# Routed experts of a decoder layer: all three products in four 32-column groups of TensorE

## What was changed

The tokens are split in three blocks of 32 (`r`), the output columns in four quarters (`q`). Each product has a 32-token block as its 32 stationary columns and writes to PSUM partitions 32q to 32q+31, so each q is one 32-column group of TensorE. Gate and up share a moving operand of 128 columns (2 products x 2 halves x 32 features). h stays in that layout through Silu and the product with up, and one VectorE block transpose turns all of it, so the TensorE transpose and its copy go. The down products write quarter rows of 256 columns, ScalarE copies 128x768 in place of 96x1024, and three indirect DMAs scatter quarter rows in place of one that scatters whole rows, with their own index table.

```diff
             def scatter(b, sem):
-                pool.indirect_dma_start(out=g.y_dram, out_offset=bass.IndirectOffsetOnAxis(ap=scol[b][0:CAP, :], axis=0),
-                                        in_=yy[b][:, :], in_offset=None,
-                                        bounds_check=T * TOPK - 1, oob_is_err=False).then_inc(sem, 16)
+                for r in range(XG):
+                    pool.indirect_dma_start(out=y_quarters, out_offset=bass.IndirectOffsetOnAxis(ap=scol[b][:, r:r + 1], axis=0),
+                                            in_=yy[b][:, r * DQ:(r + 1) * DQ], in_offset=None,
+                                            bounds_check=4 * T * TOPK - 1, oob_is_err=False).then_inc(sem, 16)
...
             def gate_up_products(b, w):
                 for k in range(KC):
-                    for j, (row_major, col_major) in enumerate(((gate0(b), gate1(b)), (up0(b), up1(b)))):
-                        first, last = k == 0 and j == 0, k == KC - 1 and j == 1
-                        if not last:
-                            nc.tensor.matmul(col_major, WG[w][:, j, k, P:2 * P], xt[b][:, k, :], start=first, stop=False)
-                        nc.tensor.matmul(row_major, xt[b][:, k, :], WG[w][:, j, k, 0:P], start=False, stop=False)
-                        if last:
-                            ins = nc.tensor.matmul(col_major, WG[w][:, j, k, P:2 * P], xt[b][:, k, :], start=False, stop=True)
+                    w4 = WG[w][:, :, k, :].rearrange("p j (h q f) -> p j h q f", h=2, q=4)
+                    for r in range(XG):
+                        for q in range(4):
+                            ins = nc.tensor.matmul(g.PS[32 * q:32 * q + 32, 2 + b, r * P:(r + 1) * P], xt[b][:, k, 32 * r:32 * r + 32],
+                                                   w4[:, :, :, q, :], start=k == 0 and r == 0, stop=k == KC - 1 and r == XG - 1)
                 return ins
...
-            def h_transpose(b):
-                return nc.tensor.transpose(g.PS[:, 4, 0:CAP], hh[b][:, :], g.ident[0:CAP, 0:CAP])
...
             def down_products(b, w):
                 for j in (1, 0):
-                    for h in range(2):
-                        ins = nc.tensor.matmul(rows_of(b)[:, h, :], ht[b][:, j, :], WD[w][:, j, h * 512:(h + 1) * 512], start=j == 1, stop=j == 0)
+                    for r in range(XG):
+                        for q in range(4):
+                            ins = nc.tensor.matmul(rows_of(b)[32 * q:32 * q + 32, r * DQ:(r + 1) * DQ], ht[b][:, j, 32 * r:32 * r + 32],
+                                                   WD[w][:, j, q * DQ:(q + 1) * DQ], start=j == 1 and r != 1, stop=j == 0 and r != 0)
                 return ins
...
             def silus(b):
-                nc.scalar.activation(sg[b][:, :], gate0(b), ACT.Silu)
-                return nc.scalar.activation(sgt[b][:, :], gate1(b), ACT.Silu)
+                return nc.scalar.activation(sg[b][:, :, :], gu(b)[:, :, 0, :], ACT.Silu)
...
-            copy_ht = lambda b: nc.vector.tensor_copy(ht[b][:, 0, :], g.PS[:, 4, 0:CAP])
-
-            def gate(b):
-                nc.vector.tensor_tensor(hh[b][:, :], sg[b][:, :], up0(b), ALU.mult)
-                return nc.vector.tensor_tensor(ht[b][:, 1, :], sgt[b][:, :], up1(b), ALU.mult)
+            gate = lambda b: nc.vector.tensor_tensor(hh[b][:, :, :], sg[b][:, :, :], gu(b)[:, :, 1, :], ALU.mult)
+            turn_h = lambda b: nc.vector.transpose(ht[b][:, :, :].rearrange("p h (r j) -> p r h j", r=XG),
+                                                   hh[b][:, :, :].rearrange("p r (h f) -> p r h f", h=2))
```

More of the change, by code:

```diff
@@ L1912, in table @@
                 pe.wait_ge(s["table_spread"], 1)
-                nc.tensor.transpose(g.PS[0:CAP, 1, 0:NE], tabr, g.ident[0:NE, 0:NE])
                 for q in range(XG):
@@ L2076, in _ @@
             dve.wait_ge(s["table_t"], 1)
-            V.tensor_copy(g.slots[0:CAP, :], g.PS[0:CAP, 1, 0:NE])
             link(V.tensor_copy(g.gslots[:, :, :], g.PS[:, 1, P:P + XG * P].rearrange("p (q b) -> p q b", b=P)[:, :, 0:NE]))
+            link(V.tensor_scalar(g.yslots[:, :, :], g.gslots[:, :, :], 4.0, g.quarter[:, 0:1], ALU.mult, ALU.add))
             link(V.tensor_scalar(g.gslots[:, :, :], g.gslots[:, :, :], 3, None, ALU.logical_shift_right))
@@ L2110, in _ @@
                     link(ins)
+            V.tensor_scalar(g.otok[:, :, :], g.otok[:, :, :], 4.0, None, ALU.mult)
             V.tensor_copy(g.over[0:1, 64:65], inc[0:1, NE - 1:NE])
@@ L2116, in phase_moe @@
 def phase_moe(nc, g, x):
-    names = ("o_clear", "o_cleared", "o_quarter", "o_scattered", "o_rows", "xt_copied", "gu_done", "silu_ready", "h_ready", "ht_done", "ht_copied", "y_done",
-             "y_copied", "o_gathered", "o_w", "o_xtc", "o_gu", "o_silu", "o_h", "o_ht", "o_htc", "o_y",
+    names = ("o_clear", "o_cleared", "o_quarter", "o_scattered", "o_rows", "xt_copied", "gu_done", "silu_ready", "h_ready", "ht_copied", "y_done",
+             "y_copied", "o_gathered", "o_w", "o_xtc", "o_gu", "o_silu", "o_h", "o_htc", "o_y",
              "o_yc", "o_stored", "icol", "icol_seen", "o_free", "x_zeroed", "residual_rows", "residual_added")
@@ L2131, in phase_moe @@
         xt = [sb(f"xt{i}", [P, KC, CAP]) for i in range(2)]
[L2132 to L2137, removed]
+        free, orow, otok = sb("over_free", [NOV, CAP]), sb("over_row", [P, XG]), sb("over_token", [P, XG])
+        sg, hh, ht = ([sb(f"{n}{i}", sh) for i in range(2)] for n, sh in (("sg", [P, XG, 2 * 32]), ("h", [P, XG, 2 * 32]), ("ht", [P, 2, CAP])))
+        yy = [sb(f"y{i}", [P, XG * DQ]) for i in range(2)]
+        scol = [ctx.enter_context(nc.sbuf_tensor(f"moe_scol{i}", [P, XG], I32)) for i in range(2)]
         hrow = g.XT[:, :, :].rearrange("p k t -> p (k t)")[:, 0:NT * D].rearrange("p (t d) -> p t d", d=D)
@@ L2141, in phase_moe @@
         h_quarters = g.h_dram.rearrange("t (a c) -> (t a) c", a=4)
-        rows_of = lambda b: g.PS[0:CAP, 5:7, :] if b else g.PS[0:CAP, 0:2, :]
-        gate0, up0 = (lambda b: g.PS[0:CAP, 2 + b, 0:P]), (lambda b: g.PS[0:CAP, 2 + b, P:2 * P])
-        gate1, up1 = (lambda b: g.PS[:, 2 + b, 2 * P:2 * P + CAP]), (lambda b: g.PS[:, 2 + b, 3 * P:3 * P + CAP])
+        y_quarters = g.y_dram.rearrange("s (a c) -> (s a) c", a=4)
+        rows_of = lambda b: g.PS[:, 5 * b:5 * b + 2, :].rearrange("p b n -> p (b n)")[:, 0:XG * DQ]
+        gu = lambda b: g.PS[:, 2 + b, 0:XG * P].rearrange("p (r j f) -> p r j f", r=XG, j=2)
         BODY = NE // NW - 1
@@ L2185, in scatter @@
             def scatter(b, sem):
-                pool.indirect_dma_start(out=g.y_dram, out_offset=bass.IndirectOffsetOnAxis(ap=scol[b][0:CAP, :], axis=0),
-                                        in_=yy[b][:, :], in_offset=None,
-                                        bounds_check=T * TOPK - 1, oob_is_err=False).then_inc(sem, 16)
+                for r in range(XG):
+                    pool.indirect_dma_start(out=y_quarters, out_offset=bass.IndirectOffsetOnAxis(ap=scol[b][:, r:r + 1], axis=0),
+                                            in_=yy[b][:, r * DQ:(r + 1) * DQ], in_offset=None,
+                                            bounds_check=4 * T * TOPK - 1, oob_is_err=False).then_inc(sem, 16)
             gidx = lambda u, c: (gcol[u][:, :], g.gslots[:, :, c].rearrange("p q o -> p (q o)"))
-            sidx = lambda b, c: (scol[b][0:CAP, :], g.slots[0:CAP, c])
+            sidx = lambda b, c: (scol[b][:, :], g.yslots[:, :, c].rearrange("p q o -> p (q o)"))
             col = lambda i, u: bass.ds(i * NW + u, 1) if not isinstance(i, int) else slice(i * NW + u, i * NW + u + 1)
@@ L2201, in step @@
                 if not isinstance(i, int) or i * NW + u >= 2:
-                    pool.wait_ge(s_y[u % 2], i * 16 * NW // 2 + 16 * (u // 2))
+                    pool.wait_ge(s_y[u % 2], i * 16 * XG * NW // 2 + 16 * XG * (u // 2))
                 indices(*sidx(u % 2, col(i, u)), i * 2 * NW + NW + 2 * u + 3 if not last else (i + 1) * NW + NE - NW + u + 1)
@@ L2219, in _ @@
             for b in range(2):
-                pool.wait_ge(s_y[b], 16 * NE // 2)
+                pool.wait_ge(s_y[b], 16 * XG * NE // 2)
             total = pool.value_load(g.over[0:1, NE:NE + 1], min_val=0, max_val=NOV)
             with pool.If(total > 0):
-                pool.memset(free[:, :], float(NONE)).then_inc(s["o_clear"], 1)
+                pool.memset(free[:, :], float(4 * NONE)).then_inc(s["o_clear"], 1)
                 pool.wait_ge(s["o_clear"], 1)
@@ L2236, in _ @@
                         with nc.allow_non_contiguous_dma(reason="slots of one overflow block"):
-                            pool.dma_start(orow[0:CAP, :], g.slot_dram[bass.ds(i * CAP, CAP), :]).then_inc(s["o_rows"], 16)
                             for a in range(4):
-                                pool.dma_start(otok[32 * a:32 * a + 32, :], g.tok_dram[bass.ds(i * CAP, CAP), :].rearrange("(q j) o -> j (q o)", j=32)).then_inc(s["o_rows"], 16)
-                        pool.wait_ge(s["o_rows"], i * 80 + 80)
```

(40 more changed lines are left out.)

## What the kernel has to compute

```python
def expert_block(args):
    tok, e = args
    xb = x_pad[tok]
    h = jax.nn.silu(xb @ w_exp_gate[e]) * (xb @ w_exp_up[e])
    return h @ w_exp_down[e]
...
routed = jnp.zeros((T + 1, D), jnp.float32).at[row_tok].add(
    yb.reshape(n_rows, D).astype(jnp.float32) * row_w[:, None])[:T]
```

## Baseline

| | |
|---|---|
| time, median of 3 runs | 1812.0 us (1811.71 to 1813.2) |
| profiled execution, span | 1810.0 us |
| mean granted TensorE clock | 0.974 |
| TensorE busy | 1710.1 us, 94% |
| VectorE, ScalarE, GpSimd busy | 36%, 18%, 24% |
| DMA moved | 352.27 MB, mean 195 GB/s |

### One profiled run, no edit

One profiled execution on the slowest core, in us unless ns is written; L12 is line 12 of the kernel. 1 busy time (PEld: TensorE's weight loads), 2 busy tenths in 40 slices (PEclk: granted clock), 3 DMA queues, 4 the chain that ended last, 5 costly groups with the idle time before them and its releaser, 6 DMA issues. The chain is left out here.

```text
span 1810.0 us, 25239 instructions
## 1 busy us (share of the span) xinstructions
PE 1710.1 (94%) x9860; PEld 1305.6 (72%) x9860; DVE 643.6 (36%) x1085; ACT 322.4 (18%) x599; POOL 428.6 (24%) x597
## 2 busy tenths in 40 slices
PE   7999999988869999998999899999999999999957
PEld 6887775547659999887844357778787777878733
DVE  1471003437446664261433843221222222122207
ACT  0010002535521212313001111111111111111111
POOL 3100000220033342000000134434444443443200
PEclk8999998999989999999999889999999999999979
DMA  6576424002020000324231628999999999999647
GB/s 211 188 232 211 151 80 170 12 15 68 24 70 9 28 13 1 95 78 146 87 145 48 279 77 299 364 354 363 374 366 358 363 359 356 358 362 357 246 162 307
DMA packets 108108, 352.27 MB, mean 195 GB/s; under 512 B 17205, under 2 KB 38797, under 8 KB 88956
## 3 DMA queue, kind: packets, MB, share of 16 engines
q1 hardware_dynamic: 87860, 303.48, 46.3%
q0 software_dynamic: 20176, 47.80, 7.5%
HBM read 333.49 MB, written 34.06 MB: 203 GB/s over the span
## 5 line engine op out<-in xcount | busy, mean ns | idle before, releaser
L2263 PE MATMUL PS<-w_gu,moe_xt 128*96 128x128 f32 x2048 | 384.0, 274 | 0.0
L2262 PE MATMUL PS<-moe_xt,w_gu 128*128 128x96 f32 x1920 | 348.3, 263 | 3.5 <-DVE moe_xt L2374 3.5
L2262 PEld LDWEIGHTS PS<-moe_xt,w_gu 128*128 128x128 f32 x1920 | 291.3, 192 | 21.5 <-issue 21.5
L2263 PEld LDWEIGHTS PS<-w_gu,moe_xt 128*96 128x96 f32 x2048 | 255.0, 166 | 0.0
L348 PE MATMUL PS<-XT,in_w 128*128 128x260 f32 x1024 | 230.8, 387 | 5.1 <-PEq L2577 5.1
L2274 PE MATMUL PS<-w_d,moe_ht 128*96 128x512 f32 x512 | 230.4, 593 | 0.4 <-issue 0.4
L348 PEld LDWEIGHTS PS<-XT,in_w 128*128 128x128 f32 x1024 | 195.5, 192 | 39.1 <-issue 9.3
L2181 POOL DMA_INDIRECT rows<-scratch_h,gather_index x180 | 183.9, 1022 | 91.0 <-POOL gather_index L2174 51.5
L2274 PEld LDWEIGHTS PS<-w_d,moe_ht 128*96 128x96 f32 x512 | 78.7, 164 | 103.0 <-issue 103.0
L2380 DVE TENSOR_TENSOR moe_h<-moe_sg,PS 96x128 f32<-96x128 f32 x64 | 18.1, 283 | 349.4 <-ACT moe_sgt L2328 349.4
L2186 POOL DMA_INDIRECT scratch_expert_rows<-moe_y,moe_scol x64 | 61.0, 953 | 294.5 <-DVE moe_xt L2374 168.9
(11 more groups left out here) (446 smaller groups left out, 2052.5 us busy)
## 6 DMA issues: line engine op xcount, KB each, us to landing
w_gu<-in_w_exp_gate SPq DMA_DIRECT2D x64, 1024.0 KB
w_gu<-in_w_exp_up SPq DMA_DIRECT2D x64, 1024.0 KB
w_d<-in_w_exp_down SPq DMA_DIRECT2D x64, 1024.0 KB, 6.5
in_w<-in_w_in SPq DMA_DIRECT2D x16, 1024.0 KB, 6.6
fin_row<-scratch_expert_rows SPq DMA_DIRECT2D x16, 1024.0 KB, 20.4
OT<-in_cache_sb_k SPq DMA_DIRECT2D x24, 256.0 KB, 3.8
OT<-in_cache_sb_v SPq DMA_DIRECT2D x24, 256.0 KB, 3.0
in_q_spread<-scratch_q POOLq DMA_DIRECT2D x16, 256.0 KB, 5.1
```

The lines of the kernel that those rows point to most:

```text
L2262: nc.tensor.matmul(col_major, WG[w][:, j, k, P:2 * P], xt[b][:, k, :], start=first, stop=False)
L2263: nc.tensor.matmul(row_major, xt[b][:, k, :], WG[w][:, j, k, 0:P], start=False, stop=False)
```

## Timing with the edit

Slower: a run takes 7.8% more time than it did.

The changed kernel takes 1955.2 us (median of 4 runs, 1946.7 to 1960.2) against 1812.6 us: a ratio of 1.078, 95% interval 1.076 to 1.081, so 143 us slower where 16 us faster was forecast.

The account below looks back on a forecast made before the run. The prediction took the experts' transfers, 9.8 us each, as the limit once TensorE's work shrank. From 1812 us it took off 26 us and added 10 us for the scatter, giving 1796 us, range 1772 to 1840.

Parts of the forecast that it names:

- TensorE sets the pace of the experts, with DMA close behind it: Routed experts before the change: TensorE never idle over an expert's 10.23 us, DMA engines busy for 0.96 of it.
- Four groups at once, some 8.3 us of TensorE an expert: Expert products: four 32-column groups assumed to overlap, taking TensorE to some 8.3 us an expert, 1.9 us less.
- An expert drops to the time of its transfers, 9.8 us, which makes the kernel 26 us faster: Routed experts: transfers become the limit, saving 0.4 us for each of 64 experts, 26 us.
- The transfers need 9.8 us an expert: DMA in the routed experts: 0.96 of 10.23 us, so 9.8 us an expert.
- The quarter-row scatter costs 0.15 us an expert by its smaller pieces, 10 us in all: Expert output scatter: same bytes in four times as many pieces, an estimated 0.15 us an expert, 10 us in all.
- GpSimd at about 9.4 us, just under the transfers: GpSimd in the experts: three scatters for one add 2.6 us, giving about 9.4 us, still just under the transfers.
- The named danger: Experts: quarter-row scatters and longer GpSimd chain make 10.6 us each, kernel 1836 us; chance of slower by over 0.2%, 0.27.

## Looking back

### Why the prediction was wrong

The main cause: TensorE ran out of instructions. The change raised its weight loads and matmuls from 146 to 480 an expert, so its loop of four experts grew from 584 to 1920 of them. It no longer ran without fetches: it was fetched again on every pass, 138 packets of 16 KB over 56 experts where the kernel before had 2, behind 3 MB of weights an expert. (A loop that runs pass after pass without such packets is called resident here.) The stops took 4.5 us an expert. An expert went from 10.22 to 12.74 us and the kernel from 1812.6 to 1955.2 us. With two buffers of weights and rows and loops of two experts in place of four, the same grouped products took 1828.6 us with no packet in the loop, while that edit made the kernel before slower, 1871.3 us.

Point by point:

- "TensorE sets the pace of the experts, with DMA close behind it": right for the kernel before, where TensorE was busy for the whole stretch and DMA for 0.96.
- "Four groups at once, some 8.3 us of TensorE an expert": right, and a little better. Without stops the expert took 7.83 us, 5.35 for gate and up and 2.48 for down. Four groups do overlap. The Trainium skill, page "TensorEngine Tiling (Array Packing)", section "Tiling Modes", says that different tiles can load weights and multiply in parallel. The trace agrees: a load and a matmul of 128 columns began every 28 ns, so four took 112 ns, about the 106 ns that one of 96 or 128 columns took before.
- "An expert drops to the time of its transfers, 9.8 us, which makes the kernel 26 us faster": the step that failed. An expert took 12.74 us, with TensorE idle for want of instructions and the DMA engines busy for 0.80 of a stretch in its middle. The sum went from TensorE's work straight to the next data limit and held no term for getting the instructions to TensorE. The instruction count an expert, 3.3 times as large, stood in the loops of the diff, and the page before had a queue of its own for instructions. Of the 12.74 us, 7.83 are the products and 4.5 the stops. The rest, 0.4, fits a granted clock below full: on the mean it was 0.62 from 1417.0 to 1421.5 us, mostly the lower of its two levels, behind a stop of 3.6 us, and 46 weight loads took 4.16 us there where 48 took 2.49 at full clock.
- The stops have two parts. About 2.3 of the 4.5 us stood where the loop jumps back, the rest inside the body. Writing out TensorE's loop, so that it never jumps back, gave 1.78 us an expert (1860.1 us); it took away the stops at the jump, and those inside the products grew by some 0.7 us an expert. Cutting the weight bytes to an eighth took away the stops inside the body and left those at the jump (9.82 us an expert, 1778.1 us in one run).
- "The transfers need 9.8 us an expert": close. With a third of the products left out and all transfers kept an expert took 9.61 us, at 393 GB/s.
- "The quarter-row scatter costs 0.15 us an expert by its smaller pieces, 10 us in all": a price that no row had, and no run shows it. In the run with a third of the products left out, transfers with the quarter rows were busy for at most 9.6 us an expert, against 9.8 in the kernel before. There is a cost at the end: from the last copy of rows to the first read of the final phase it is 20.2 us against 12.0. Of these 8.2 us, 4.6 are the last experts' scatters, issued one after the other on GpSimd; the other 3.6 lie between the last issue and the read.
- "GpSimd at about 9.4 us, just under the transfers": the order was wrong, by little. With a third of the products left out, GpSimd took 9.59 us an expert in the median, waited for nobody and set the pace. The named danger, an expert of 10.6 us by scatters and GpSimd, wasn't what happened: in the changed kernel GpSimd waited 119 of 400 us for rows.

So the products were as fast as forecast, behind a limit that wasn't in the sum. But no version that did all the work was faster than the kernel before: 1828.6 and 1860.1 us, against 1812.6. With instruction supply out of the way, and the third token block left out, the kernel took 1758.3 us. What the full product would take with a resident loop and four buffers wasn't run. As its 7.83 us of TensorE are less than GpSimd's 9.59, something near 1758 us is an estimate from these two numbers, not shown.

### What to carry to other kernels

Splitting products into smaller ones multiplies instructions. Count them for a loop's body and for a microsecond, and put the supply of instructions in the sum as a limit beside engines and transfers. A loop body of 1280 loads and matmuls stayed resident here and one of 1920 did not; when the loop doesn't fit, a shorter body was worth 127 us even with half the buffers, and the loop written out 95 us, though neither won back all that the change had lost. Long idle times marked "issue" in the middle of a product, at a fixed count of instructions, with packets of the instruction queue beside them, are the mark of it.

### What the runs showed of the hardware

- The cost of fetching depends on how fast instructions are used and on what else the DMA engines carry: 256 instructions in about 18 us were hidden (ratio 1.000 with the loop written out); 256 in about 4 us gave stops of up to 3.8 us inside the products under 3 MB of weights an expert, and none over 0.3 us there with an eighth of the bytes.
- From the start of the last 16 KB packet ahead of a stop's end to TensorE's next weight load it took 2.4 us (median of 55 stops), though the packet itself took about 1 us.
- A jump back in a loop that isn't resident cost two stops, some 3.4 and 3.3 us with light traffic and 9.3 us together under 3 MB of weights an expert: one at the jump, one seven weight loads later. The Trainium skill, page "Runtime: NRT & Kernel Launch", section "Instruction fetch mechanics", says that a taken branch to a target out of reach forces a fetch before execution goes on; the first stop agrees. The second has a likely cause that no run tests. In each of the 13 passes behind a jump, stops inside the body come 508, 636 and 890 loads after it, which is 4, 5 and 7 times 128, less a few. So it seems to lie on a boundary of 256 instructions like them: the jump would land seven loads ahead of such a boundary, and the next block would be late.
- Four 32-column groups in float32 kept one weight load and one matmul going every 28 ns (192 in 5.35 us), 128 columns each.
